# Adaptive vectors of two layers in six column groups, five of them inside the merge of layer 0

**Profiler page.** One profiled execution on the slowest core, in us unless ns is written; L12 is line 12 of the kernel. 1 busy time (PEld: TensorE's weight loads), 2 busy tenths in 40 slices (PEclk: granted clock), 3 DMA queues, 4 the chain that ended last, 5 costly groups with the idle time before them and its releaser, 6 DMA issues.

```text
span 3297.5 us, 32748 instructions
## 1 busy us (share of the span) xinstructions
PE 2722.8 (83%) x12315; PEld 1554.4 (47%) x12315; DVE 883.5 (27%) x1868; ACT 604.8 (18%) x1191; POOL 214.2 (6%) x360
## 2 busy tenths in 40 slices
PE   8998897978999998577777759887978995777775
PEld 3354335544544443444444434654656774444443
DVE  0125525143476711200000022533133112000001
ACT  1213320035300002011111112321043001111111
POOL 4000000000000000011111110000000000111111
PEclk9998999979999999699999979988989997999998
DMA  9310110201245420599999951110211443999994
GB/s 317 124 55 26 32 51 0 64 13 39 83 141 164 149 78 18 215 419 420 420 421 420 419 230 51 52 58 26 64 32 58 135 148 125 420 418 419 420 419 177
DMA packets 234797, 605.13 MB, mean 184 GB/s; under 512 B 24074, under 2 KB 178248, under 8 KB 182992
## 3 DMA queue, kind: packets, MB, share of 16 engines
q1 hardware_dynamic: 219536, 580.07, 46.3%
q0 software_dynamic: 14336, 20.68, 1.8%
q10 hardware_dynamic: 832, 3.15, 0.2%
HBM read 605.91 MB, written 21.50 MB: 190 GB/s over the span
## 4 chain that ended last, share of the span: by engine, by line
PE 52%; DMA 28%; DVE 8%; ACT 4%; issue 2%; DVEq 2%; ACTq 2%; SPq 1%; PEldq 0%; POOLq 0%; POOL 0%; PEld 0%
DMA arena<-in_moe_w_up_dram 27%; PE ps L1350 15%; PE ps L539 12%; PE ps L1649 4%; PE ps L541 4%; PE ps L1389 3%; PE ps L611 1%; DVE small L1003 1%; ACTq L974 1%; DMA arena<-in_w_ada_dram 1%; ACT arena L972 1%; PE ps L1288 1%; PE ps L673 1%; PE ps L411 1%; PE ps L1275 1%
## 5 line engine op out<-in xcount | busy, mean ns | idle before, releaser
L1649 PE MATMUL ps<-arena,Y 128*64 128x256 f32 x4224 | 497.9, 390 | 180.4 <-DMA arena<-in_moe_w_up_dram 101.5
L1649 PEld LDWEIGHTS ps<-arena,Y 128*64 128x64 f32 x4224 | 312.1, 140 | 392.6 <-DMA arena<-in_moe_w_up_dram 130.4
L539 PE MATMUL ps<-hT,arena 128*128 128x512 f32 (+1 forms) x1216 | 457.3, 533 | 32.4 <-DVEq L334 18.2
L539 PEld LDWEIGHTS ps<-hT,arena 128*128 128x128 f32 x1216 | 238.1, 198 | 241.4 <-issue 215.2
L1350 PE MATMUL ps<-hT,arena 128*128 128x512 f32 (+1 forms) x1024 | 337.9, 488 | 7.6 <-issue 6.9
L1350 PEld LDWEIGHTS ps<-hT,arena 128*128 128x128 f32 x1024 | 192.1, 190 | 143.5 <-issue 131.1
L1664 PE MATMUL ps<-arena,scr 128*64 128x512 f32 x1056 | 241.2, 597 | 10.3 <-ACT scr L1682 8.5
L1693 DVE TENSOR_TENSOR scr<-scr,ps 128x256 f32<-128x256 f32 x66 | 27.8, 421 | 650.4 <-PE ps L1649 650.4
L1350 PE MATMUL ps<-Y,arena 128*128 128x512 f32 (+1 forms) x512 | 172.8, 491 | 7.7 <-issue 7.3
L643 DVE SCALAR_TENSOR_TENSOR arena<-arena,sc 128x256 f32<-128x256 f32 x336 | 147.9, 481 | 13.3 <-issue 0.9
L1664 PEld LDWEIGHTS ps<-arena,scr 128*64 128x64 f32 x1056 | 79.7, 137 | 126.1 <-issue 104.8
(11 more groups left out here) (304 smaller groups left out, 2725.2 us busy)
## 6 DMA issues: line engine op xcount, KB each, us to landing
arena<-in_moe_w_gate_dram SPq DMA_DIRECT2D x66, 2048.0 KB, 27.3
arena<-in_moe_w_up_dram SPq DMA_DIRECT2D x66, 2048.0 KB, 27.4
arena<-in_moe_w_down_dram SPq DMA_DIRECT2D x66, 2048.0 KB, 27.4
arena<-in_w_in_dram SPq DMA_DIRECT2D x76, 1024.0 KB, 5.2
arena<-in_w_ada_dram SPq DMA_DIRECT2D x48, 1024.0 KB, 10.6
arena<-in_w_branch_dram SPq DMA_DIRECT2D x32, 512.0 KB, 3.5
arena<-in_w_out_dram SPq DMA_DIRECT2D x8, 1024.0 KB, 5.1
arena<-moe_outputs POOLq DMA_DIRECT2D x6, 1024.0 KB, 7.2
```

The costliest lines, as they stand in the source:

```text
L539: last = pe.matmul(bank[:, t["t0"]:], w, hT[:, k, t["t0"]:], start=(k == 0), stop=(k == KT - 1))
L1649: last = pe.matmul(ps[2 + j][BLK * q:BLK * q + BLK, 0:256], x, wexp(h, j)[:, k, 256 * q:256 * q + 256], start=(k == 0), stop=(k == KT - 1))
```

**Timings so far.**

| what | value |
|---|---|
| median of 3 runs | 3299.86 us (3299.45 to 3307.22) |
| the profiled execution, its time | 3299.36 us |
| the profiled execution, its span | 3297.5 us |
| TensorE matmuls busy | 2722.8 us, 83% of the span |
| VectorE busy, ScalarE busy | 883.5 us (27%), 604.8 us (18%) |
| moved by DMA | 605.13 MB, mean 184 GB/s; 420 GB/s while experts stream |
| 0 to 117 us: TensorE matmuls, DMA share, rate | 100.81 us busy, 0.97, 295 GB/s |
| 861 to 1210 us: TensorE, VectorE, DMA share | 339.96 and 197.12 us busy, 0.43 |

**Reference program.**

```
mod = silu(c) @ w_ada[L] + b_ada[L]        # 6 vectors of 1024, for each of two streams
s1, sc1, g1, s2, sc2, g2 = split(mod, 6)
h = rmsnorm(x, norm1_g[L]) * (1 + sc1) + s1
p = h @ w_in[L]                            # 1024 x 10000, feeds four mixing branches
y = [mlstm(p), hyena(p), diff_attention(p), gqa(p)]
x = x + g1 * (sum(sigmoid(gate_n(p)) * (y[n] @ w_branch[L, n])) @ w_out[L])
x = x + g2 * experts(rmsnorm(x, norm2_g[L]) * (1 + sc2) + s2)
```

**Change tried.** The two adaptive matrices become six groups of 2048 columns. A chunk is now 128 rows of one group, so that each partition gets one row of 8 KB. Its four matmuls use a stationary operand of 32 columns (two of them filled, the others zero) and write to four groups of 32 partitions of one bank. Group 0 (shift and scale of the first norm of layer 0) is made behind the squares of the first norm; the other five, 40 chunks, are made three chunks to a merge step of layer 0. The counter behind the drains gives way to counters that the matmuls raise anyhow. The scales of a norm are a step of their own.

```diff
-        sc = sb("sc", [P, 16])
+        sc = sb("sc", [P, KT, 32])
...
+        GROUPS = 3 * DEPTH
+
+        def ada_chunk(n, k):
+            L, g = n // 3, n % 3
+            at_ = NSLOT + k if n == 0 else NSLOT + WIDE // 2 + (8 * n + k) % (WIDE // 2)
+            m = chunk([(lambda m: slot(m, 1, 2048)[:, 0, :],
+                        a["w_ada"][L, P * k:P * k + P, 2048 * g:2048 * g + 2048])], at_)
+            freed[m] = ("ada_used", 8 * n + k + 1)
+            ada_m.setdefault(n, []).append(m)
+
+        for k in range(KT):
+            ada_chunk(0, k)
+
+        LATER = [(n, k) for n in range(1, GROUPS) for k in range(KT)]
+        ada_of_merge = lambda i2: LATER[3 * i2 - 3:3 * i2] if i2 >= 1 else []
+        ends_in_merge = lambda i2: [n for n, k in ada_of_merge(i2) if k == KT - 1]
...
                 last.then_inc(sig("projected"), 1)
-                if t["last"]:
-                    pe.drain().then_inc(sig("chunk_used"), 1)
...
-                for k in range(KT):
-                    last = pe.matmul(row_bank(c)[0:2, 0:256], sc[:, k::8], slot(m, KT, 256)[:, k, :],
-                                     start=(k == 0), stop=(k == KT - 1))
-                last.then_inc(sig("ada_row_summed"), 1)
-                pe.drain().then_inc(sig("chunk_used"), 1)
...
+        ada_row = lambda n: scr[:, 3 if n else 1, :]
+        ada_bank = lambda n: ps[6 + n % 2]
+
+        def tensor_ada(pe, n, k):
+            if k == 0 and n >= 2:
+                pe.wait_ge(sig("ada_modulated"), n - 1)
+            if k == 0 and n == 1:
+                pe.wait_ge(sig("vectors_copied"), 2)
+            m = ada_m[n][k]
+            arrived(pe, m)
+            for j in range(4):
+                last = pe.matmul(ada_bank(n)[32 * j:32 * j + 32, :], sc[:, k, :],
+                                 slot(m, 1, 2048)[:, 0, 512 * j:512 * j + 512], start=(k == 0), stop=(k == KT - 1))
+            last.then_inc(sig("ada_used"), 1)
+
+        def tensor_ada_turn(pe, n):
+            pe.wait_ge(sig("ada_row_copied"), n + 1)
+            for i in range(4):
+                last = pe.transpose(ada_bank(n)[:, P * i:P * i + P], ada_row(n)[:, P * i:P * i + P], ident)
+            last.then_inc(sig("ada_turned"), 1)
+
+        def scalar_ada(act, n):
+            act.wait_ge(sig("ada_used"), KT * n + KT)
+            if n >= 1:
+                act.wait_ge(sig("ada_turned"), n)
+            act.activation(ada_row(n), ada_bank(n)[:, :], ACT.Copy).then_inc(sig("ada_row_copied"), 1)
...
-                    pe.drain().then_inc(sig("chunk_used"), 1)
-                if L + 1 < DEPTH:
-                    tensor_ada_sum(pe, L + 1, ada_of_merge(i2 - 1), ps[6])
+                if L == 0:
+                    for group in ends_in_merge(i2 - 1):
+                        tensor_ada_turn(pe, group)
+                    for group, k in ada_of_merge(i2):
+                        tensor_ada(pe, group, k)
...
-                if half == 1 and L + 1 < DEPTH:
-                    vector_ada_weigh(dve, L + 1, ada_of_merge(i // 2))
+                if half == 1 and L == 0:
+                    for group in ends_in_merge(i // 2 - 1):
+                        vector_ada(dve, group)
...
-            tensor_ada(pe, range(4), ps[5])
             pe.wait_ge(sig("inputs"), 32)
             tensor_turn(pe, book, rows_src(rowsY))
-            tensor_ada(pe, range(4, 24), ps[5])
-            tensor_vectors(pe, 0, ps[6])
-            pe.wait_ge(sig("constants"), 16)
             meet(pe, me, book)
             for L in range(DEPTH):
                 t0 = lo(L)
                 tensor_rms(pe, book)
+                if L == 0:
+                    tensor_vectors(pe, 0, ps[7])
+                    for k in range(KT):
+                        tensor_ada(pe, 0, k)
+                    tensor_ada_turn(pe, 0)
```

More of the change, by code:

```diff
@@ L211, in backbone @@
         chunks = []
+        freed = {}
         ring_at = [0]
@@ L287, in backbone @@
                     merge_m[L].append((g, b))
-                    if L + 1 < DEPTH:
-                        i2 = 4 * jj + n - 1
-                        ada_m.setdefault(L + 1, []).extend(
-                            ada_chunk(L + 1, c) for c in (range(2 * i2, min(2 * i2 + 2, 24)) if i2 >= 0 else ()))
+                    freed[g] = ("merge_gate", 32 * L + 2 * len(merge_m[L]))
+                    freed[b] = ("merge_branch", 32 * L + 2 * len(merge_m[L]))
+                    if L == 0:
+                        for n_, k in ada_of_merge(4 * jj + n):
+                            ada_chunk(n_, k)
             wout_m[L] = [chunk([(lambda m: slot(m, KT, 256),
@@ L296, in backbone @@
                          for c in range(4)]
+            for c in range(4):
+                freed[wout_m[L][c]] = ("out_projected", 8 * L + 2 * c + 2)
         n_conv = 0
@@ L299, in backbone @@
             t["q"] = q
+            freed[t["m"]] = ("projected", q + 1)
             if t["kind"] == "conv":
@@ L380, in rows_dst, with scalar_rms @@
             return lambda g: rows[:, g // 2, 512 * (g % 2):512 * (g % 2) + 512].rearrange("p (i t) -> p i t", i=4)
-        def scalar_rms(act, book, L, which, t0=0):
+        def scalar_rms(act, book, L, which, t0=0, before=None):
             b = book.base("square", KT)
@@ L398, in scalar_rms @@
             n = book.base("scaled", KT)
+            if before is not None:
+                before()
+            act.wait_ge(sig("scales"), 2 * L + which + 1)
             for k in range(KT):
@@ L412, in tensor_rms, with vector_scales @@
                   .then_inc(sig("square_summed"), 1)
+        def vector_scales(dve, L, which):
+            o = 24 * which
+            for s in range(2):
+                dve.scalar_tensor_tensor(gs[:, :, s], mods[:, L, o + 8:o + 16, s], 1.0,
+                                         v(L, ("norm1", "norm2")[which], 0, KT), ALU.add, ALU.mult)
+            dve.drain().then_inc(sig("scales"), 1)
         def vector_rms(dve, book, L, which, t0=0):
             c = book.base("rms", 1)
[L416 to L421, removed]
             dve.wait_ge(sig("rms"), c + 1)
@@ L592, in vector_project @@
                 pass
[L597 to L609, removed]
-                for k in range(KT):
-                    last = pe.matmul(row_bank(c)[0:2, 0:256], sc[:, k::8], slot(m, KT, 256)[:, k, :],
-                                     start=(k == 0), stop=(k == KT - 1))
-                last.then_inc(sig("ada_row_summed"), 1)
-                pe.drain().then_inc(sig("chunk_used"), 1)
[L615 to L654, removed]
-                pe.drain().then_inc(sig("chunk_used"), 1)
-        def vector_ada(dve, L, bank):
-            dve.tensor_tensor(mods[:, L, :, :], bank[:, 0:96].rearrange("p (c s) -> p c s", s=2),
-                              v(L, "b_ada", 0, 48).unsqueeze(2).to_broadcast([P, 48, 2]), ALU.add)
+        ada_row = lambda n: scr[:, 3 if n else 1, :]
@@ new lines, in vector_ada @@
+        def vector_ada(dve, n):
+            L, c0 = n // 3, 16 * (n % 3)
+            dve.wait_ge(sig("ada_turned"), n + 1)
+            dve.tensor_tensor(mods[:, L, c0:c0 + 16, :].rearrange("p (j i) s -> p j i s", j=4),
+                              ada_bank(n)[:, :].rearrange("p (i j r) -> p j i r", i=4, j=4)[:, :, :, 0:2],
+                              v(L, "b_ada", c0, 16).rearrange("p (j i) -> p j i", j=4).unsqueeze(3)
+                              .to_broadcast([P, 4, 4, 2]), ALU.add).then_inc(sig("ada_modulated"), 1)
@@ L678, in vector_gates @@
         def vector_gates(dve, L):
+            dve.wait_ge(sig("constants"), 16)
             dve.wait_ge(sig("gates_projected"), L + 1)
@@ L1363, in scalar_merge @@
                 act.activation(scr[:, i % 3, t0:], ps[i % 3][:, t0:], ACT.Sigmoid).then_inc(sig("merge_sigmoid"), 1)
+                if L == 0 and i % 2 == 1:
+                    for group in ends_in_merge(i // 2):
+                        scalar_ada(act, group)
         def vector_merge(dve, L, book):
@@ L1391, in tensor_out @@
                 last.then_inc(sig("out_projected"), 1)
-                if j % 2 == 1:
-                    pe.drain().then_inc(sig("chunk_used"), 1)
         def vector_out(dve, L, book):
@@ L1838, in scalar_vectors @@
             act.activation(vecs[:, L, 0:N1], bank[:, 0:N1], ACT.Copy)
-            act.activation(vecs[:, L, N1:N1 + N2], bank[:, 128:128 + N2], ACT.Copy)
+            act.activation(vecs[:, L, N1:N1 + N2], bank[:, 128:128 + N2], ACT.Copy)\
+               .then_inc(sig("vectors_copied"), 1)
         @block.sync
@@ L1848, in stream @@
                     fills, at_slot, before = chunks[m]
-                    if m in ada_m[1]:
+                    if m == ada_m[1][0]:
                         sp.wait_ge(sig("attention_left"), 1)
                     if before is not None:
-                        sp.wait_ge(sig("chunk_used"), before + 1)
+                        sp.wait_ge(sig(freed[before][0]), freed[before][1])
                     for dst, src in fills:
```

(44 more changed lines are left out.)

**Predicted.** TensorE was taken to set the end at the head and in layer 0's merge. Head -93, merge +21 and drains -15 summed to -87 us, 3213 us; the forecast was 3215 us, between 3198 and 3248.

**Effect.** Faster: a run takes 3.9% less time than it did.

The changed kernel takes 3176.32 us (median of 4 runs, 3168.44 to 3181.56) against 3303.54 us (median of 4 runs, 3299.45 to 3313.62): the ratio is 0.9609, with a 95% interval of 0.9576 to 0.9641, or 127 us less (119 to 140). The forecast was 3215 us with a range of 3198 to 3248, so the direction was right and the size of the gain was too small.

The account below looks back on a forecast made before the run.

Parts of the forecast that it names:

- the drains: Behind each chunk: issue gaps of 0.26 us go, some 60 to 70 of them on the path, 15 us less.
- price of the sums: Merge of layer 0: the old weighing's sums go, 2.18 us and a gap per two chunks, 12 times 2.4, 29 us less.
- The head: Start of the kernel: eight chunks stay of 24, first scaled tile at 36 us instead of about 129, 93 us less.
- The merge: Merge of layer 0: old sums go (29 us less), 40 chunks, five turns, entering and leaving come in; 21 us more.
- The overlap: Merge of layer 0: four groups of 32 columns overlap, about 125 ns a record, 1.0 us a chunk, 40 us for 40.
- limited by weight loads: Merge of layer 0: weight loads limit the narrow records in four groups to about 125 ns each.
- The five turns: Merge of layer 0: five turns come in with the 40 chunks, 5 us more.
- entering and leaving the narrow form: Merge of layer 0: entering and leaving come in with the 40 chunks, 5 us more.
- The way to the other side: Merge of layer 0: no group overlap, 40 chunks cost 144 us, not 40; 3317 us, 0.5% slower; over 0.3% slower: 0.03.

**Why the prediction was right in direction and too small.**

**The main cause.** The first cause of the gain is the head: before, 24 chunks were multiplied one after another ahead of the first norm, and now eight are, behind the squares of the norm and in four column groups side by side, so that the first projection starts at 44.1 us in place of 130.2, 86 of the 118 us between the two spans. The second is that TensorE no longer drains behind each weight chunk: with 120 of the drains alone put back into the changed kernel it takes 3214.14 us in place of 3176.32. The two parts were also taken apart from the other side: with the drains alone taken out of the kernel before it takes 3250.41 us in place of 3304.95, and the new way of making the adaptive vectors takes the other 74 us, to 3176.32. The new work in the merge of layer 0 hardly costs anything net, since the drains that went there pay for it: that stage went from 371.9 to 370.6 us.

**The step that failed: the drains, forecast at 15 us less, measured 33 to 38.** The forecast had "gaps of 0.26 us on issue, some 60 to 70 of them on the path". It was wrong twice. The size was read from idle time. In layer 1's merge a gate chunk took 7.37 us from start to start with a drain and 6.91 us without, 0.46 us, of which 0.22 us showed as idle; the rest lies inside what the profile books as busy. And the number was too small: 120 drains lay on TensorE's stream, and some with no idle row at all cost time as well (in the kernel before, a gate chunk of layer 1 without such a row took 7.27 us). The idle time on issue ahead of the matmuls of the merges was 14.2 us in the kernel before, about what the forecast named. With the 120 drains alone put back into the changed kernel it was 33 us longer by the spans and 38 us by the medians. With all 168 drains taken away, those at the head and those of the old sums too, the kernel before was 55 us faster. Some 10 us of that are the 24 drains behind the old sums (the 20.7 us by which layer 0's merge fell, less the 10.7 us of its chunks' drains), which the forecast had inside its price of the sums.

On why a drain costs more than its gap, the Trainium skill, page "TensorE: Matmul & The Clock Gate", section "Step-by-step: what each phase is for", states that in a stream the drain of one matmul overlaps the fill of the next, and that a single isolated matmul cannot hide its drain. The trace agrees in kind: the time from chunk to chunk fell by more than the idle time that vanished. That the lost overlap is the whole of the price was not shown.

**The head, forecast at 93 us less, measured 86.** Right in kind. The forecast put the first scaled tile at 36 us; it came at 42.9. The forecast had the squares and the root done at about 30 us and gave 6 us to all that follows. The root was done at 26.3 us, earlier than that. But TensorE then stood until 31.0 us for small loads by GpSimd, which the forecast did not have, and from there the products, their copy, turn and scales took 11.9 us. With the transposes that need the small loads moved behind the products, the products waited for their own weights, the last of which arrived at 36.6 us, and only 2 to 3 us came back. Fewer chunks ahead of the norm, and the norm's squares ahead of them, matter more than the overlap there: with the four matmuls of a chunk in one column group the head was 15 us longer, so 71 of the 86 us come without the overlap. Sixteen chunks of 3.93 us would be 63 us of these; what the new order gives by itself was not tried.

**The merge, forecast at 21 us more, measured 9 apart from its chunks' drains.** The overlap, on which the forecast turned, was sized right. The expert blocks' two groups of 64 columns overlapped by half, and from that the forecast took four groups of 32 to overlap fourfold, 1.0 us a chunk. Measured were 0.90 us a chunk by the starts, 36 us for the 40. The Trainium skill says the same on the page "TensorEngine Tiling (Array Packing)", section "Overview": up to four times the speed for a dimension of at most 32. The trace agrees: 0.113 us a record against 0.43 us at full width, 3.8 times, and with all four matmuls of a chunk in one group 2.9 us a chunk or more. The reason given, "limited by weight loads", did not hold: the weight loads of these chunks were busy for 11.2 us where their matmuls were for 46.6 us, and each four records of four groups start 0.43 us after the last four, as two records at full width do, so that the 512 columns set the pace. The five turns took 0.53 us each, not 5 us together, and the 5 us for entering and leaving the narrow form, for which the forecast gave no reason, did not show. With the 28.8 us of the old sums (12 times 2.40) gone, that makes 36 + 3 - 28.8 = 10 us more; measured were 10.7 us for the drains of the stage's chunks, put back alone, less the 1.3 us by which the stage fell, 9.4 us.

**The sum.** Forecast: -93 + 21 - 15 = -87 us. With the terms as measured by the spans: head -86.1, merge of layer 0 apart from its chunks' drains +9.4, drains -32.6, together -109 us against -118. Most of the other 9 us can be placed: 4.5 us between the first projection and the merge of layer 0, which fell by 10.9 us where the drains put back cost 6.4 (taken out of the kernel before they gave 9.6 there), 3.0 us between the ends of the merges and the experts, where putting the drains back made the stretch 1.5 us shorter in each layer, and 1.2 us in layer 1 up to the end of its merge. Why was not found; all of it is less than runs of one kernel differ by (13 us in the changed kernel, 14 us in the one before). By the medians the gain is 127 us.

**The way to the other side.** The strongest rival was that the groups do not overlap at all, with 3317 us. They do overlap. And even with the four matmuls of a chunk in one group the kernel took 3268 us, faster than before, since the drains and the head's chunks pay for it.

**What to carry to other kernels.**

Price a drain on TensorE by the time from chunk to chunk, not by the idle time in front of the next matmul: here it was 0.3 to 0.5 us in the merges, of which about half showed as idle, and 120 of them made 1.0 to 1.2% of the kernel. A counter raised by the last matmul of a chunk gives the same permission to reload at no cost that could be seen. A matrix times a few vectors belongs into column groups side by side, where its weights stream at nearly four times the rate, and behind a stage whose loads leave room; at the head of this kernel the loads came next behind it.

**What the runs showed of the hardware.**

- A drain has a price that depends on what surrounds it: 0.46 to 0.49 us between chunks of 256-column matmuls in layer 1's merge (0.44 us on the mean of the stage), 0.33 us in the merge of layer 0, and less in the projections (3.9 us for 24 in layer 1). At the head of the kernel before, 0.17 us between chunks of matmuls with a stationary operand of two columns (3.93 against 3.76 us from start to start).
- Alternating between matmuls at full width and matmuls in four groups of 32 columns had no price that the starts show: in a step of the merge the gate chunk took 13.84 us, the branch chunk 6.87 us and 24 narrow records 2.71 us from start to start, and a full-width chunk behind a narrow one was no longer than any other.
- At the head of the changed kernel TensorE's granted clock was 1.00 from 15 to 24 us, and 0.75 from 31.46 to 40.80 us, behind 7.5 us without work. The sets of four narrow records started 0.86 us apart at first, at the lower of the two levels (1.2 GHz), and then 0.43 us apart, at the upper (2.4 GHz).
- With rows of 8 KB the head came close to the expert stream's 420 GB/s, but not for long. The first row below has the rate of the changed kernel from 0 to 45 us in 40 slices of 1.1 us: 391 to 434 GB/s from 3.4 to 15.8 us, and mostly far less behind that, though the DMA engines were busy all the time. The row of the window from 31 to 44 us (window: length, busy us and count of each engine, granted clock, DMA share, GB/s) has 269 GB/s at a share of 1.12.

```profile
GB/s 0 78 189 421 422 415 393 434 391 399 416 408 408 416 391 232 318 295 232 317 281 342 372 223 251 358 389 383 393 341 306 235 176 227 207 274 188 303 258 203
```

```profile
31.00:44.00 13.00, 10.46 (x70) 2.96 (x70) 0.75 (x4) 2.06 (x6) 10.11 (x15) 0.80 1.12 269
```

GpSimd issued its small loads one after another from 2.2 us on, so also while the rate was high. What lowered it later was not tried.
